# Search rounds spread over more units, and the pair step's small work moved to ScalarE

### What does this kernel compute?

```python
score = jnp.einsum("bqhs,bqh->bqs", jax.nn.relu(s), wb)      # query blocks of 128
score = jnp.where(causal[None], score, NEG)
_, idx = lax.top_k(score, topk)                              # topk = 128
...
logits = jnp.einsum("bqhd,bqkhd->bhqk", q, k_sel) * (D ** -0.5)
logits = jnp.where(valid[:, None], logits, NEG)
p = jax.nn.softmax(logits, axis=-1)
o = jnp.einsum("bhqk,bqkhd->bqhd", p, v_sel)
```

### What was edited?

The 48 search rounds become one list, taken in portions that a table fixes: aq 2, 0, 4, 5; av 5, 4, 3, 3; dk 4 each; dq 1 each; dv 1, 1. Before it was 4 rounds with each aq and av unit, 3 with each dk unit and 1 with each dq unit. The rounds stand behind the unit's pair step where there is one. ScalarE multiplies the maximum by the negated scale, and copies both transposed heads from block 1 on; VectorE copies both in block 0. The second half of the low part is split behind the pair also in av, and `dK 0` and `dec 0` stand ahead of the last values product.

```diff
--- before.py
+++ after.py
@@ -128,21 +128,37 @@
             if s[2] == AH - 1:
                 plan.append(("causal", s[1]))
     plan.append(("norm", "ak"))
+
+    search = [("topk", qb, i, 16) for qb in range(1, NT) for i in range(16)]
+    rounds = {"aq": (2, 0, 4, 5), "av": (5, 4, 3, 3), "dk": (4, 4, 4, 4), "dq": (1, 1, 1, 1), "dv": (1, 1, 0, 0),
+              "ag": (0, 0, 0, 0)}
+
+    def seek(name, n):
+        for _ in range(rounds[name][n]):
+            plan.append(search.pop(0))
+
     for n in range(4):
         unit("aq", n)
-        plan.append(("topk", 1, n, 4))
         if n == 0:
             plan.append(("root", "ak"))
         if n == 1:
             plan.append(("scale", "ak"))
+        seek("aq", n)
     plan.extend([("kT", j) for j in range(4)])
     plan.append(("norm", "aq"))
+
+    def plan_unit():
+
+        return max(s[1] for s in plan if s[0] == "main") + AHEAD
+
     def pair(p):
 
         if p:
             plan.extend([("pt", 2 * p - 2), ("pt", 2 * p - 1)])
         if p < PAIRS:
             plan.append(("qk", p))
+        else:
+            plan.extend([("dK", 0), ("dec", 0)])
         if p:
             plan.append(("av", p - 1))
             if p % QP == 0:
@@ -152,7 +168,6 @@
 
     for n in range(4):
         unit("av", n)
-        plan.append(("topk", 2, n, 4))
         if n == 0:
             plan.append(("root", "aq"))
             plan.extend([("qT", j) for j in range(4)])
@@ -160,27 +175,24 @@
             plan.append(("scale", "aq"))
         if n >= 2:
             pair(n - 2)
-
-    def plan_unit():
-
-        return max(s[1] for s in plan if s[0] == "main") + AHEAD
+            plan.append(("second_lo", plan_unit()))
+        seek("av", n)
 
     for n in range(4):
         unit("dk", n)
         pair(n + 2)
         plan.append(("second_lo", plan_unit()))
-        plan.extend([("topk", 3, 3 * n + i, 16) for i in range(3)])
+        seek("dk", n)
     for g, before, first in (("dq", "dk", 6), ("dv", "dq", 10), ("ag", "dv", 14)):
         for n in range(4):
             if (g, n) == ("ag", 3):
-                plan.extend([("fourbanks",), ("dK", 0), ("dec", 0)])
+                plan.append(("fourbanks",))
             unit(g, n)
             plan.append(("conv", before, n))
             if (g, n) != ("ag", 3):
                 pair(first + n)
                 plan.append(("second_lo", plan_unit()))
-            if g == "dq":
-                plan.append(("topk", 3, 12 + n, 16))
+            seek(g, n)
             if g == "ag":
                 plan.append(("dQ", n))
         if g != "ag":
@@ -1010,19 +1022,21 @@
                 elif kind == "qk":
                     for i in (2 * a[0], 2 * a[0] + 1):
                         n = (i // AH + 1) * P
-                        act.wait_ge(nmx_ready, i + 1)
+                        if i == 0:
+                            act.wait_ge(q_scale_ready, 2)
+                        wait_out(act, ("qk", i))
+                        nc.scalar.activation(nmx[:, i:i + 1], mx[:, i:i + 1], ACT.Copy,
+                                             scale=q_neg[:, i:i + 1]).then_inc(nmx_ready, 1)
                         if i >= 2:
                             wait_full(act, ("pt", i - 2))
-                        if i == 0:
-                            act.wait_ge(q_scale_ready, 2)
+                        act.wait_ge(nmx_ready, i + 1)
                         nc.scalar.activation(prob[:, i % 2, 0:n], masked[:, i % 2, 0:n], ACT.Exp, bias=nmx[:, i:i + 1],
                                              scale=q_pos[:, i:i + 1], accum_out=p_sum[:, i:i + 1]).then_inc(exp_done, 1)
                 elif kind == "pt":
                     i = a[0]
                     n = (i // AH + 1) * P
-                    if i % 2 == 0:
-                        if i >= 2:
-                            wait_av(act, i // 2 - 1)
+                    if i >= AH:
+                        wait_av(act, i // 2 - 1)
                         copy_out(s, probT[:, i % 2, 0:n], src=at_bank(s)[:, 0:n])
                 elif kind == "dz_table":
 
@@ -1274,15 +1288,10 @@
                         nc.vector.tensor_tensor_reduce(masked[:, i % 2, 0:n], at_bank(key)[:, 0:n], score[:, qb, 0:n],
                                                        1.0, TAKEN, ALU.add, ALU.max, mx[:, i:i + 1]).then_inc(
                                                            free(key), 1)
-                        wait_out(dve, key)
-                        if i == 0:
-                            dve.wait_ge(q_scale_ready, 2)
-                        nc.vector.tensor_scalar(nmx[:, i:i + 1], mx[:, i:i + 1], q_neg[:, i:i + 1], None,
-                                                ALU.mult).then_inc(nmx_ready, 1)
                 elif kind == "pt":
                     i = a[0]
                     n = (i // AH + 1) * P
-                    if i % 2:
+                    if i < AH:
                         if i >= 2:
                             wait_av(dve, i // 2 - 1)
                         wait_full(dve, s)
```

### What did one profiled run look like?

How to read it: one execution, slowest core, us unless ns; L and a number is a source line. 1 busy time by engine, 2 the same in 40 slices (tenths; PEclk the granted TensorE clock), 3 DMA queues, 4 the chain that set the end, 5 groups by cost and what they waited for, 6 DMA issues and landing times.

```text
span 401.1 us, 8006 instructions
## 1 busy us (share of the span) xinstructions
PE 372.7 (93%) x3082; PEld 298.2 (74%) x3082; DVE 247.4 (62%) x551; ACT 185.0 (46%) x361; POOL 204.5 (51%) x177
## 2 busy tenths in 40 slices
PE   7799999999994999899899999899999688999996
PEld 7589776688873777677577777788888566899875
DVE  1824333699998288889898768779772024235432
ACT  5744545726515225243572574377577123335410
POOL 3558243097393264445657676759669333202410
PEclk9999999999998799999999999999999899999999
DMA  8653311114033013111111123113113610000022
GB/s 261 209 172 90 121 53 54 52 52 143 20 102 106 0 55 99 58 54 52 52 54 52 54 59 100 54 53 106 52 55 104 216 57 5 2 2 2 26 80 105
DMA packets 17205, 30.53 MB, mean 76 GB/s; under 512 B 3416, under 2 KB 3856, under 8 KB 17168
## 3 DMA queue, kind: packets, MB, share of 16 engines
q1 hardware_dynamic: 17168, 30.02, 23.6%
HBM read 27.92 MB, written 2.10 MB: 75 GB/s over the span
## 4 chain that ended last, share of the span: by engine, by line
PE 62%; DVE 23%; issue 7%; ACT 2%; POOL 2%; DMA 2%; SPq 0%; DVEq 0%; POOLq 0%; ACTq 0%
PE bank L641 36%; PE bank L660 6%; DVE arena L1240 5%; DVE arena L1322 5%; DVE small L1239 4%; PE bank L604 3%; PE bank L747 2%; PE bank L728 2%; PE bank L790 2%; DVE arena L1260 2%; DVE arena L1320 2%; PE bank L764 2%; POOL rstd L1473 2%; PE bank L864 2%; DMA arena<-in_x 2%
## 5 line engine op out<-in xcount | busy, mean ns | idle before, releaser
L1467 POOL TENSOR_TENSOR w_lo<-w_raw,w_hi 128x512 fp32r<-128x512 f32 (+1 forms) x89 | 121.3, 1385 | 72.1 <-ACT w_hi L922 71.9
L927 ACT ACTIVATE arena<-bank 128x512 f32<-128x512 f32 (+5 forms) x83 | 42.4, 530 | 99.7 <-PE bank L604 49.2
L641 PE MATMUL bank<-in_hi,w_hi 128*128 128x512 f32 (+2 forms) x168 | 66.7, 397 | 1.5 <-DVE in_lo L1169 1.0
L641 PE MATMUL bank<-w_hi,in_hi 128*128 128x512 f32 x160 | 66.3, 414 | 0.3 <-ACT arena L927 0.3
L1555 POOL TENSOR_SCALAR arena<-arena,small 128x128 f32<-128x128 f32 (+3 forms) x32 | 35.7, 1127 | 59.2 <-DVE small L1305 59.2
L641 PE MATMUL bank<-in_lo,w_hi 128*128 128x512 f32 (+2 forms) x168 | 64.7, 385 | 0.1
L641 PE MATMUL bank<-in_hi,w_lo 128*128 128x512 f32 (+2 forms) x168 | 64.7, 385 | 0.0
L641 PE MATMUL bank<-w_lo,in_hi 128*128 128x512 f32 x160 | 63.0, 394 | 0.0
L641 PE MATMUL bank<-w_hi,in_lo 128*128 128x512 f32 x160 | 63.0, 394 | 0.0
L922 ACT ACTIVATE w_hi<-w_raw 128x1024 fp32r<-128x1024 f32 (+1 forms) x45 | 47.0, 1048 | 26.6 <-PE bank L641 22.3
L1322 DVE SCALAR_TENSOR_TENSOR arena<-arena,cols 128x512 f32<-128x512 f32 x36 | 40.5, 1125 | 1.3
(11 more groups left out here) (179 smaller groups left out, 550.9 us busy)
## 6 DMA issues: line engine op xcount, KB each, us to landing
w_raw<-in_w_in SPq DMA_DIRECT2D x36, 512.0 KB, 3.5
arena<-in_x SPq DMA_DIRECT2D x8, 512.0 KB, 4.9
w_raw<-in_w_out SPq DMA_DIRECT2D x8, 512.0 KB, 3.7
out<-arena SPq DMA_DIRECT2D x8, 256.0 KB, 2.0
w_raw<-in_w_in SPq DMA_DIRECT2D x1, 288.0 KB, 6.6
consts<-constants SPq DMA_DIRECT2D x1, 144.0 KB, 3.9
gate<-constants SPq DMA_DIRECT2D x1, 80.0 KB, 6.0
dnw<-in_dn_norm_w SPq DMA_DIRECT2D x1, 64.0 KB, 5.5
```

The source lines that it names most:

```text
L641: ins = nc.tensor.matmul(dst, a, b, start=(k == k_tiles(name)[0] and m == 0), stop=(k == k_tiles(name)[-1] and m == 2))
L927: nc.scalar.activation(dst, at_bank(key)[:, :] if src is None else src, func, **kw).then_inc(free(key), 1)
L1467: nc.gpsimd.tensor_tensor(w_lo[:, u % SPLIT_RING, c], w_raw[:, u % RAW_RING, c], w_hi[:, u % SPLIT_RING, c].bitcast(F32), ALU.subtract).th ...
```

### What were the times without the change?

| | |
|---|---|
| median of 3 runs | 404.4 us |
| profiled execution, its own time | 402.85 us |
| span of its trace, which the rows refer to | 401.1 us |
| busy: TensorE / VectorE / ScalarE / GpSimd | 372.7 / 247.4 / 185.0 / 204.5 us |
| chain that ended last: TensorE / VectorE / issue | 62% / 23% / 7% |
| search, max over 256 to 512 columns (L1239), 48 times | 26.7 us, 557 ns each |
| search, replace (L1240), 48 times | 26.0 us, 543 ns each |
| start to start of two rounds at 384 columns | 1.25 us |

### Did it help?

The kernel now needs 2.4% more time.

The changed kernel takes 413.84 us (median of 4 runs, 410.89 to 415.0); the kernel before took 404.6 us beside it (401.9 to 405.19). The ratio is 1.024, with a 95% interval of 1.0196 to 1.0284: slower, though the interval does not settle whether by more than 2%. The profiled execution took 414.38 us, its trace spans 412.6 us.

The account below looks back on a forecast made before the run. TensorE (93% busy) was taken to bound the kernel, its idle time being what can be won. Gains of 7.4 + 3 + 0.5 less 2.5 made 8.4 us, giving 396 us, range 391.5 to 401 us.

Parts of the forecast that it names:

- The hole at 120 us and its clock loss: TensorE idle 5.1 us at 120 to 130 us behind VectorE's search rounds, then 2.3 us at lower clock; 7.4 us won.
- VectorE's 7.36 us wait for TensorE: VectorE's idle time after the 120 us stretch, which six deferred search rounds (7.5 us) were to fill.
- ScalarE's help: 24 copies and 32 small products on ScalarE free VectorE about 0.5 us a pair step, half counted for later reciprocals.
- the other 7 idle us: TensorE's remaining idle time between 60 and 280 us; about 3 us regained as the values product skips VectorE's copy.
- The fuller dk steps: Pair steps in dk, with more VectorE work after the rounds were deferred, were to cost about 2.5 us.
- dK and dec moved: dK and dec placed before the last values product were to give perhaps 0.5 us.
- The other side: ScalarE's chain delays 16 pair steps by 0.7 us, dk costs 4 more: 411 us; slower by over 1% 0.06.

### Why was the prediction wrong?

Forecast were 396 us and a faster kernel; measured were 413.84 us against 404.6 us.

The main cause is the negated maximum (the small product that the exponential needs as its bias) on ScalarE. With it back on VectorE and all else changed the kernel took 405.34 us, so it is worth 8.5 us. Four kernels with the new plan part it from the copies: 405.02 us with neither moved to ScalarE, 405.34 us with the copies moved, 412.87 us with the negated maximum moved, 413.84 us with both. VectorE gave away two products of 0.21 us a pair step and got a longer wait for them: its reciprocals must wait for both exponentials, each of which now has another ScalarE instruction (289 ns) in front of it in the same queue. From the first mask to the end of the second reciprocal the step took 2.71 us instead of 2.21 us, and the reciprocals waited 25.0 us between 115 and 285 us instead of 8.0 us (12.5 us with the negated maximum back). At the second reciprocal of that step VectorE was 1.0 us ahead of the kernel before with the new plan alone (170.96 against 172.00 us), 2.1 us ahead with the copies moved as well (169.87 us), and 1.6 us behind with the negated maximum moved too (173.64 us). It is the waiting and not the place of the work: with the negated maximum left on ScalarE and one search round of each pair step put between the masks and the reciprocals the kernel took 392.68 us, and the waits fell to 9.6 us.

VectorE's lateness becomes expensive where a queue passes it on. At the ends of dq and dv ScalarE's evacuation waits for VectorE's convolution with the transposed heads behind it, so TensorE stood still (4.38 us at the first) and then ran a unit in 7.24 us instead of 5.67 us at a lower clock. With nothing but that evacuation put behind the heads the kernel took 405.05 us, although VectorE's reciprocals waited as long as in the changed kernel (25.6 us). So the loss needs a late VectorE and a way from it to TensorE, and taking away either leaves 1.0 to 1.4 us of it. TensorE pays most of it as slower matmuls and not as idle time: of the 11.5 us between the two traces, 8.5 us are more busy time for the same 3082 matmuls and 3.0 us are more idle time. The changed kernel had two stretches of 10 us with 5.5 and 2.6 us of idle time where the kernel before had 1.7 and 0 us, and the clock after them was 0.77 and 0.73; the kernel before had one such stretch, with 5.1 us at 120 us and 0.78 after it. Over the whole trace it stood at the lower level for about 27 us instead of 10. The copies on ScalarE are not the main cause: divided as before, with the rest of the change kept, the kernel took 412.87 us. The late VectorE then reached TensorE through its own copies, for which TensorE waited 12.6 us (7.3 us in the kernel before). On the old plan ScalarE's new work took the kernel from 403.9 to 407.92 us, about half of what it cost on the new one; what in the new plan doubles it was not tested.

The steps of the prediction ("hole" is a stretch in which TensorE stands idle):

- *The hole at 120 us and its clock loss, 7.4 us, go.* Mis-sized: 4.2 us were gained up to the values product of pair 1. The deferred rounds let the masks of pair 0 begin at 118.90 us (forecast near 117, before 121.43), but three rounds still stood before VectorE's two copies, TensorE waited 2.3 us, and the next unit took 7.24 us.
- *Six search rounds moved behind the first pairs fill VectorE's 7.36 us wait for TensorE.* Held in the main: VectorE's busy time from 130 to 140 us rose from 1.70 to 5.99 us.
- *ScalarE's help frees 0.5 us a pair step of VectorE, half of it is given back by later reciprocals.* This step failed, and in sign. The part of a step from the masks to the reciprocals grew by 0.5 us, and both moves together put VectorE 2.7 us behind the new plan alone at the step at 170 us (173.64 against 170.96 us), the negated maximum 3.8 us behind and the copies 1.1 us ahead. The 24 copies of ScalarE were also not all new: it had made 16 before, so VectorE was rid of 8.
- *TensorE gets back 3 of the other 7 idle us since the values product no longer waits for VectorE's copy.* It did not. Between 115 and 285 us its wait for VectorE's copies fell from 7.3 to 4.6 us, but the one for ScalarE's copies rose from 2.9 to 5.9 us and the one for GpSimd's scaling from 1.6 to 3.4 us: 14.4 us of waits in all, where it had 12.1 us.
- *The fuller dk steps cost 2.5 us.* Too little, it seems. With the new plan alone, TensorE was 4.8 us ahead of the kernel before at pair 2 and 2.5 us behind at pair 12, a loss of 7.3 us over the steps that got the six rounds. That the rounds are its cause was not tested by itself. So the plan alone took 405.02 us, a ratio of 1.0023, and left no gain for the rest to build on.
- *dK and dec moved bring 0.5 us.* Not measured by itself.
- *The other side: ScalarE's longer chain of negated maximum, exponential and copy delays every step by 0.7 us, 411 us.* This is close to what happened (0.5 us a step, 413.84 us), and slower by over 1% had been given a chance of 0.06. That the number lies so near is in part luck, since its gain of 7.4 us was 4.2 us and most of the loss came as time at the low clock, which it did not count. What it also missed is on whose side the delay counts: not for TensorE, which needs the result a unit later, but for VectorE, which stands in line for it.

Two statements of the Trainium skill bear on this. *ScalarE: Activation LUTs*, section *What ACT_TABLE_LOAD costs*, gives 186 ns + 0.833 ns per column for an ACTIVATE and about 93 ns more for a pointer operand, from which I estimate 280 ns for one column with the scale as a pointer; the trace agrees with 289 ns. *TensorE: Matmul & The Clock Gate*, section *Architectural detail*, calls the queues of ScalarE and VectorE strict FIFO; the trace agrees, since VectorE idled 0.81 us twice in a step with a search round that needed nothing from ScalarE behind the reciprocals.

Not settled: what makes up the 21 us between 413.84 us and the 392.68 us with a round between masks and reciprocals. On TensorE's side the two traces (20.5 us apart) part it into 9.8 us of busy time, most of it from the low clock, and 10.7 us of idle time. On VectorE's side the reciprocals waited 15.4 us less, and the 12 scalings of 128x512 values that open a convolution took 6.9 us instead of 11.8 us: in the changed kernel six of them ran beside a GpSimd split, at 1.12 to 1.61 us each, and with the round in between none did. How much of the gain each of these brought was not tested.

### What carries over to other kernels?

Before moving a small operation off a busy engine, follow its result: if the busy engine soon waits for it in order, the move trades 0.2 us of work for a longer wait, and busy time falls while the kernel slows. Count the stretch from what the engine sends to what it takes back, and put independent work of that length into it; here one search round in each such stretch took 5% off the changed kernel and brought it 2.7% below the kernel before. Six long vector operations also no longer ran beside GpSimd's there, so not all of that is the round's own. And where a third engine's queue holds something for the slow engine ahead of something for the bounding one, any lateness is passed on; swap the two.

### What did the runs show of the hardware?

- A low clock follows holes, but not every one: in the changed kernel the clock of 190 to 200 us was 0.71 with TensorE busy 4.46 us, and that of the next 10 us 0.77; in the kernel before, the stretch of 190 to 200 us, busy 8.34 us, and the next one ran at 1.00.
- A tiny VectorE operation can be held up by GpSimd: the scaling of 128x32 values (L1270) took 1.34 us beside a GpSimd split that ended when it did. In the kernel before, where GpSimd stood idle, the same operation took 0.18 us. A scaling of 128x512 values (L1329) took 0.49 us at 168.16 us with GpSimd idle and 1.12 us at 175.06 us beside a split. The row of L1270 and GpSimd's in the timeline after, 117 to 120 us:

```profile
116.38 2.57 POOL L1476 TENSOR_TENSOR w_lo<-w_raw,w_hi 128x512 fp32r<-128x512 f32 x2
...
117.65 1.34 DVE L1270 TENSOR_SCALAR small<-rstd 128x32 f32<-128x32 f32 x1
```
